# Down projection weights of the experts: issued from ScalarE's queue instead of SyncE's

### What does this kernel compute?

```python
def run_block(args):
    xblk, e = args
    return (jax.nn.silu(xblk @ w1[e]) * (xblk @ w3[e])) @ w2[e]
...
out = jnp.zeros((t_tok, d), jnp.float32).at[buf_tok].add(yb.astype(jnp.float32) * buf_w[:, None])
```

### What does the change do?

The loads of the down weights leave SyncE's program and go to ScalarE's, with the same counts to wait for (`w2_used` for the half that is to be overwritten), into the queue that ScalarE owns. SyncE's loop is left with the four up chunks. The row for the final normalization is then issued directly behind the last up chunk.

```diff
-            def load_pass(p, e, prior):
-
-                sp.wait_ge(w13_used, 4 * p + 1)
-                load_w13(e, 0, slot(0), w13_in[0])
-                for c in (1, 2):
-                    sp.wait_ge(w2_used, 4 * p + 2 * c)
-                    load_w2(prior, c - 1)
+            def load_pass(p, e):
+
+                for c in range(4):
                     sp.wait_ge(w13_used, 4 * p + c + 1)
                     load_w13(e, c, slot(c), w13_in[c])
-                sp.wait_ge(w13_used, 4 * p + 4)
-                load_w13(e, 3, slot(3), w13_in[3])
...
             with sp.Fori(EARLY, NE) as e:
-                p = e + more
-                prior = sp.value_load(etab[0:1, bass.ds(p - 1, 1)], min_val=0, max_val=NE - 1)
-                load_pass(p, e, prior)
-            for h in range(2):
-                sp.wait_ge(w2_used, 4 * n_pass + 2 * h + 2)
-                load_w2(NE - 1, h)
+                load_pass(e + more, e)
             sp.dma_start(fgrow, final_g.rearrange("(o d) -> o d", o=1).broadcast_to([P, D])).then_inc(fg_in, 16)
...
-            def whole_pass(p):
+            def load_down(p, e, h):
+
+                act.wait_ge(w2_used, 4 * p + 2 * h + 6)
+                act.dma_start((slot(4), r_b[:, :])[h].rearrange("p (f n) -> p f n", f=2),
+                              e2_v[bass.ds(e, 1), :, 2 * h:2 * h + 2, :].rearrange("e p f n -> (e p) f n")
+                              ).then_inc(w2_in[h], 16)
+
+            def whole_pass(p, e):
 
                 select(p)
                 silu(p)
                 copy_windows(p)
+                load_down(p, e, 0)
+                load_down(p, e, 1)
                 for b in range(2):
                     round_output(p, b)
                 copy_hidden(p)
...
             silu(end_p)
             copy_windows(end_p)
+            load_down(end_p, NE - 1, 0)
+            load_down(end_p, NE - 1, 1)
             for b in range(2):
                 round_output(end_p, b)
             copy_hidden(end_p)
```

More of the change, by code:

```diff
@@ L542, in _ @@
             with sp.Fori(2, EARLY) as p:
-                load_pass(p, p, p - 1)
+                load_pass(p, p)
             sp.wait_ge(table_ready, 1)
-            n_pass = sp.value_load(ntab[0:1, 0:1], min_val=NE, max_val=MAXPASS)
             more = sp.value_load(ntab[0:1, 2:3], min_val=0, max_val=MAXPASS - NE)
@@ L549, in _ @@
                 with sp.If(p < more_end):
-                    prior = sp.value_load(etab[0:1, bass.ds(p - 1, 1)], min_val=0, max_val=NE - 1)
                     e = sp.value_load(etab[0:1, bass.ds(p, 1)], min_val=0, max_val=NE - 1)
-                    load_pass(p, e, prior)
+                    load_pass(p, e)
             with sp.Fori(EARLY, NE) as e:
-                p = e + more
-                prior = sp.value_load(etab[0:1, bass.ds(p - 1, 1)], min_val=0, max_val=NE - 1)
-                load_pass(p, e, prior)
-            for h in range(2):
-                sp.wait_ge(w2_used, 4 * n_pass + 2 * h + 2)
-                load_w2(NE - 1, h)
+                load_pass(e + more, e)
             sp.dma_start(fgrow, final_g.rearrange("(o d) -> o d", o=1).broadcast_to([P, D])).then_inc(fg_in, 16)
@@ L1404, in _ @@
             with act.Fori(1, EARLY) as p:
-                whole_pass(p)
+                whole_pass(p, p)
             with act.Fori(EARLY, EARLY + MAXPASS - NE) as p:
                 with act.If(p < more_end):
-                    whole_pass(p)
+                    e = act.value_load(etab[0:1, bass.ds(p, 1)], min_val=0, max_val=NE - 1)
+                    whole_pass(p, e)
             with act.Fori(EARLY, NE - 1) as e:
-                whole_pass(e + more)
+                whole_pass(e + more, e)
             silu(end_p)
             copy_windows(end_p)
+            load_down(end_p, NE - 1, 0)
+            load_down(end_p, NE - 1, 1)
             for b in range(2):
```

### What does the profiler show before the change?

How to read it: one execution, slowest core, us unless ns; L and a number is a source line. 1 busy time by engine, 2 the same in 40 slices (tenths; PEclk the granted TensorE clock), 3 DMA queues, 4 the chain that set the end, 5 groups by cost and what they waited for, 6 DMA issues and landing times.

```text
span 1763.2 us, 25439 instructions
## 1 busy us (share of the span) xinstructions
PE 1700.7 (96%) x10263; PEld 1000.1 (57%) x10264; DVE 957.7 (54%) x1188; ACT 392.2 (22%) x513; POOL 0.8 (0%) x5
## 2 busy tenths in 40 slices
PE   6999999999999999999999999999799999999996
PEld 6888567776777777786444444444344444444442
DVE  3564959867768588556343534343334353434344
ACT  3001034433333233444212212121101010101001
POOL 0000000000000000000000000000000000000000
PEclk8999999999999999999999999999999999999999
DMA  9987539888979788744999999999999999999996
GB/s 397 421 352 308 191 143 344 328 309 342 346 289 361 279 330 339 292 173 183 411 429 428 428 429 429 429 428 428 428 427 429 429 428 429 429 429 429 429 428 287
DMA packets 89701, 642.02 MB, mean 364 GB/s; under 512 B 5939, under 2 KB 6067, under 8 KB 49971
## 3 DMA queue, kind: packets, MB, share of 16 engines
q1 hardware_dynamic: 89218, 639.17, 88.6%
q0 software_dynamic: 144, 1.70, 0.2%
q10 hardware_dynamic: 290, 0.46, 0.1%
HBM read 639.21 MB, written 2.10 MB: 364 GB/s over the span
## 4 chain that ended last, share of the span: by engine, by line
PE 74%; DMA 19%; DVE 3%; issue 2%; DVEq 1%; ACT 0%; SPq 0%
PE ps L1024 18%; DMA ring<-in_exp_w 17%; PE ps L654 8%; PE ps L967 8%; PE ps L749 6%; PE ps L751 6%; PE ps L750 6%; PE ps L711 5%; PE ps L667 3%; PE ps L945 2%; PE ps L994 2%; PE ps L823 2%; PE ps L822 2%; PE ps L824 2%; DMA ring<-in_head_ada_w 1%
## 5 line engine op out<-in xcount | busy, mean ns | idle before, releaser
L1024 PE MATMUL ps<-ring 128*64 128x512 f32 x1968 | 447.1, 596 | 10.2 <-DMA ring<-in_exp_w 9.9
L1024 PEld LDWEIGHTS ps<-ring 128*64 128x64 f32 x1968 | 136.6, 137 | 275.5 <-issue 262.3
L1873 DVE SCALAR_TENSOR_TENSOR r_h<-ps,stat,r_h 128x1024 f32<-128x1024 f32 x124 | 153.6, 1279 | 126.7 <-PE ps L994 126.7
L1832 DVE TENSOR_TENSOR r_c<-ps,scale 128x512 f32<-128x512 f32 x64 | 44.3, 692 | 314.8 <-PE ps L945 305.6
L750 PE MATMUL ps<-g_lo,h_hi 128*128 128x512 f32 x512 | 199.4, 389 | 0.0
L749 PE MATMUL ps<-mix_hi,h_hi 128*128 128x512 f32 x384 | 156.6, 408 | 0.0
L1234 ACT ACTIVATE mix_hi<-ring 128x1024 fp32r<-128x1024 f32 x96 | 101.5, 1061 | 222.3 <-PE ps L751 222.3
L751 PE MATMUL ps<-mix_hi,h_lo 128*128 128x512 f32 x384 | 149.7, 390 | 0.0
L1384 ACT ACTIVATE y_hi<-ring 128x512 fp32r<-128x512 f32 x62 | 38.1, 631 | 468.7 <-DVE ring L1860 468.7
L1583 DVE SCALAR_TENSOR_TENSOR r_m<-ring,col,r_m 128x2048 f32<-128x2048 f32 x53 | 124.4, 2346 | 32.5 <-DMA ring<-in_ada_w 32.4
L654 PE MATMUL ps<-r_h,ring 128*128 128x256 f32 x640 | 140.2, 382 | 0.0
(11 more groups left out here) (285 smaller groups left out, 1736.4 us busy)
## 6 DMA issues: line engine op xcount, KB each, us to landing
ring<-in_exp_w SPq DMA_DIRECT2D x159, 2048.0 KB, 21.3
ring<-in_w_in SPq DMA_DIRECT2D x36, 2048.0 KB, 10.6
r_b<-in_exp_w SPq DMA_DIRECT2D x32, 2048.0 KB, 21.2
ring<-in_ada_w SPq DMA_DIRECT2D x56, 1024.0 KB, 8.0
ring<-in_head_w_in_w SPq DMA_DIRECT2D x20, 1024.0 KB, 14.8
ring<-in_w_o SPq DMA_DIRECT2D x8, 2048.0 KB, 9.4
ring<-in_head_ada_w SPq DMA_DIRECT2D x7, 2048.0 KB, 21.4
ring<-in_branch_w SPq DMA_DIRECT2D x6, 2048.0 KB, 8.4
```

Of the source, the lines that this page charges most:

```text
L1024: last = mm(ps[m * NWIN:(m + 1) * NWIN, 2, :], xe[:, k, :], w[:, o:o + F], start=(k == 0), stop=(k == KT - 1))
L1873: V.scalar_tensor_tensor(out=x1n, in0=ps[:, (6, 4)[t]:(6, 4)[t] + 2, :].rearrange("p b n -> p (b n)"), scalar=tok_w[:, t:t + 1], in1=x1n, ...
```

### How long did it take before?

| | us |
|---|---|
| median of 3 runs | 1764.9 (1763.28 to 1766.64) |
| profiled execution, its own time | 1765.03 |
| its span, first to last instruction | 1763.2 |
| TensorE busy | 1700.7 (96%) |
| VectorE busy | 957.7 (54%) |
| ScalarE busy | 392.2 (22%) |

### What did the forecast say?

Transfers were taken to bound the experts' stage, six loads of 4.895 us per pass. 4.8 + 3.5 + 0 = +8.3 on 1763.2 gives a span of 1771.5; with 1.83 more, 1773.3 us, range 1764 to 1781.

### Did it help?

The edit cost 0.56% of the run time.

The change makes the kernel slower: a median of 1776.2 us in 6 runs (1771.39 to 1778.0) against 1765.62 us in 6 of before (1762.79 to 1768.39), a ratio of 1.0056 with a 95% interval of 1.0039 to 1.0072. The profiled execution took 1777.92 us, its span 1776.1.

The account below looks back on a forecast made before the run.

Parts of the forecast that it names:

- What bounds the stage: Experts' stage: transfers bound it at 428 to 429 GB/s; a pass costs six 2 MB loads, 29.37 us, whatever TensorE does.
- that rival: Where both queues are loaded: two queues move bytes faster, 8.7 us off 607 us; chance 0.20, about half faster by over 0.2%.
- the dear one: Rival that it costs more, by uneven queue shares or 1% of rate lost alternating: 1778.4 or 1779 us; chance 0.13.
- The issue on ScalarE, 0: 62 down-load issues of 0.34 us each on ScalarE, ahead of the rounding of the outputs, cost 0.
- Halves: Where both queues are loaded, each gets half the engines' rate; chance 0.55, 1773.3 us.
- Order of issue: Rival: engines serve both queues in order of issue, only the final norm's row moves; +2.2, 1767.2 us, chance 0.12.
- Up 3 of the last pass: Last up load of the last pass, sharing with the down loads: lands about 25 us after issue.
- The wait moves to chunk 0: In each pass TensorE's 1.3 us wait for weights moves to chunk 0, the first up chunk, since up weights are late.
- First term, the end, 4.8: Last pass: the last up load shares with the down loads, so the last up chunk starts 4.8 us later.
- T: Start of the last pass's chunk 0: 1719.4 us expected, from 5.5 loads left; 1712.58 in the kernel before.
- Second term, the gap, 3.5: Change of loops: TensorE stands still, the shorter queue runs out, DMA engines idle 3.5 us; bounds 0 and 5.
- the +8.3 of the prediction: Whole kernel: sum of the end 4.8, the change of loops 3.5 and the issue 0, on a span of 1763.2 us.

Follow-up runs that it names:

- e2_first_loop: The change, but ScalarE issues down loads only in passes 1 to 14, SyncE the others in the old order; 1769.31 us against 1766.25 of before.
- e1_tail_on_sp: The change, but SyncE again issues the last expert's two down loads, ahead of the final norm's row; 1772.62 us against 1766.25 of before.
- e3_middle: The change, but ScalarE issues down loads only in passes 15 to 30, SyncE the others; 1777.06 us, ratio to before 1.0064.
- e5_split_after: The change, with TensorE's four table loads moved from the change of loops to between passes 7 and 8; 1772.48 us against 1765.15 of before.

### Why the prediction came true

**What bounds the stage.** Right: 428 to 429 GB/s in every full stretch, and the period too. The two waiting chunks 0 shown start 88.11 us apart, three passes of 29.37. No bytes move faster, so that rival falls. So does the dear one in the form of a price for each pass, by `e2_first_loop`. The Trainium skill (DMA: Bandwidth & Descriptors, "Issuing engines are not separate DMA queues") has transfers interleave on the same 16 engines whoever starts them, with only issue time to gain. The rates agree with that; the ratio of 1.0056 comes from which bytes are first.

**The issue on ScalarE, 0.** Right, by the row at 1738.55.

**Halves.** Right, 50.7 to 50.0. Order of issue, the rival that ended within 0.2%, falls with it. I had down loads land after 12.5 us; they take 13.8 and 14.9. By the prediction's own times half 1 would take 13.5, since it is issued at 16.0 and waits for half 0 until 17.9; what is left over, 1.3 to 1.4 us for each half, these runs don't explain. Up 3 of the last pass took 24.8 us, 25 in the prediction.

**The wait moves to chunk 0.** Right for the place of the long waits, wrong for their number. Behind a wait of 1.95 us with a slow group TensorE is 1.95 + 1.7 = 3.65 us later than it could be, nearly what it gains on the weights in three passes (3 x 1.28), so it waits again only three passes on. What it brings to the stop and to the last pass depends on where in these three passes they fall. That is argued: the runs of the change spread over 6.6 us, but those of before spread over 5.6, so the times do not show it.

**First term, the end, 4.8.** Right in size: 6.4 less 1.7 of slow matmuls is 4.7, and by so much the last up chunk starts later against the last landing (12.2 us ahead of it before, 7.5 after). The mechanism was half told. The sum has the last pass start 6.8 us later against the last byte (T at 1719.4 for 1712.58); measured are 5.5 (28.3 us ahead of the last landing for 33.8). But its words name only the last up load in front of fewer bytes. In `e1_tail_on_sp` the last loads are in the old order and 3.5 of the 6.4 us stay, so the larger part is the late start, which `e2_first_loop` and `e3_middle` trace to the passes ahead.

**Second term, the gap, 3.5.** The right place and cause, too small: 5.1 by the rates, 4.6 by the length of the transfers. With the 1.9 us from last byte to landing and the 0.8 from issue to first byte that the prediction took, the gap would be 2.9 here: the last load ahead of it lands at 1275.44 + 20.6 = 1296.0, so its bytes end at 1294.1, and the next one is issued at 1296.18 and begins at 1297.0. So the time without a byte was not taken too short. The step that was mis-sized is that the engines run at full rate up to that moment and from the other on. They move 131 GB/s from 1292 to 1294 and 33 in the next two us, nothing from 1296 to 1297, then 246, 213 and 393 in the three us after: about 1.4 us lost at the slow end and 1.0 at the slow start. The load that starts there takes 8.4 us to land, where I had taken 7.6 from the earlier trace rows.

**Left out: 1.7.** Behind the last up chunk I took the path as it was, 29.0 us. It is 30.75 in the profiled execution, since that chunk's matmuls start at the lower granted clock after a wait; `e5_split_after` shows that this does not happen each time. With 1.1 of the gap (4.6 by the length of the transfers for 3.5) it is what separates the +8.3 of the prediction from the 11.0 of the profiled execution; the medians have 10.6.

### What carries over to other kernels?

When transfers set the time of a stage, look at the order of the bytes before the number of queues: a second queue shared these engines in halves, moved no byte faster, and let one stream run ahead at the other's cost. Such a lead is paid for wherever the consumer stands still or the stage ends, so the places to look at are a stop of the consumer and the last pass, not the steady state. And test a switch between two orders for a price of its own: here it was a wait of 6.22 us.

### What did the hardware show?

A wait of TensorE can cost more than itself. Behind the waits of 1.95 us at 987.74 and 1075.85 the 16 matmuls took 5.35 us instead of 3.65, and 6.36 behind one of 6.22. The length of the wait does not tell it alone: behind another of 1.95, at 1696.40, they took 3.65, and 5.35 behind one of 1.21 at 1192.70. The granted clock does: it was 0.66 from 1745 to 1750 and 0.68 from 1192.70 to 1198, mixtures of its two levels, 2.4 GHz and 1.2, and 1.00 from 1696.40 to 1700.10. The loads that landed meanwhile do not make the difference, at 436, 430 and 434 GB/s. During the stop of 12.34 us the clock shows 0.50, the lower level. In the middle of the stage this costs nothing, since the transfers set the pace; at the last chunk it is on the path.
